# Layer norms with GpSimd sums and 1/std in PSUM, and five w_out blocks loaded from a bf16 scratch in DRAM

**Trace summary.** The page is one execution under the profiler, slowest core; times in us unless marked ns, Lnnn a source line. Parts: engine busy times, 40 slices in busy tenths (PEclk is TensorE's granted clock), DMA queues, the critical chain, the costliest instruction groups (busy, mean ns, idle before and its releaser), DMA issues.

```text
span 1340.1 us, 21639 instructions; the slowest of 8 cores (1328.8 to 1340.1 us)
## 1 busy us (share of the span) xinstructions
PE 1142.6 (85%) x7249; PEld 567.9 (42%) x7249; DVE 784.2 (59%) x1060; ACT 537.5 (40%) x865; POOL 347.2 (26%) x379
## 2 busy tenths in 40 slices
PE   0089979749999998897999768999999999999973
PEld 0034434215555544443344323444444444444452
DVE  1089968796888898884144523444344444434785
ACT  0077854215666666662145414401310320133454
POOL 1121142224556554551033312100000000000354
PEclk9999979869999999998999878999999999998987
DMA  9990056962766722128300060331221221210113
GB/s 228 222 173 8 1 120 188 289 226 47 104 108 101 116 43 52 37 48 202 117 1 1 1 110 1 45 51 33 35 45 33 39 41 32 47 34 3 63 64 125
DMA packets 32969, 108.29 MB, mean 81 GB/s; under 512 B 4080, under 2 KB 6768, under 8 KB 31584
## 3 DMA queue, kind: packets, MB, share of 16 engines
q0 software_dynamic: 17792, 45.56, 23.1%
q1 hardware_dynamic: 12768, 52.99, 12.1%
q10 hardware_dynamic: 2304, 8.39, 1.6%
HBM read 126.26 MB, written 26.21 MB: 114 GB/s over the span
## 4 chain that ended last, share of the span: by engine, by line
PE 52%; DVE 20%; DMA 9%; issue 9%; ACT 6%; POOL 1%; DVEq 0%; ACTq 0%; POOLq 0%; SPq 0%
PE PS L42 51%; DVE s_R L901 10%; DVE s_R L893 7%; ACT s_R L599 5%; DMA s_WR<-w_ada 5%; DMA s_WR<-w_out 3%; DMA nss<-s_R 1%; POOL s_U L1436 1%; DVE s_U L893 1%; DMA s_R<-sts 1%; DVE s_R L1016 1%; DVE s_U L898 1%; PE PS L446 1%; DMA s_WR<-w_up 1%; ACT s_U L599 0%
## 5 line engine op out<-in xcount | busy, mean ns | idle before, releaser
L42 PE MATMUL PS<-s_R,s_WR 128*128 128x512 bf16 (+2 forms) x3024 | 545.6, 339 | 23.6 <-DMA s_WR<-w_up 10.9
L42 PEld LDWEIGHTS PS<-s_R,s_WR 128*128 128x128 bf16 x3024 | 256.6, 99 | 308.2 <-issue 43.7
L42 PE MATMUL PS<-s_U,s_WR 128*128 128x512 bf16 (+1 forms) x1440 | 278.9, 339 | 20.6 <-ACT s_R L599 10.5
L901 DVE SCALAR_TENSOR_TENSOR s_R<-PS,s_mod,s_R 128x512 f32<-128x512 f32 (+1 forms) x168 | 121.1, 723 | 175.9 <-PE PS L42 163.1
L599 ACT ACTIVATE s_U<-PS 128x512 f32<-128x512 f32 (+1 forms) x160 | 78.2, 511 | 317.2 <-PE PS L42 312.1
L599 ACT ACTIVATE s_R<-PS 128x1024 f32<-128x1024 f32 (+4 forms) x207 | 151.5, 755 | 108.8 <-PE PS L42 47.8
L893 DVE TENSOR_TENSOR s_R<-PS,s_U 128x512 bf16<-128x512 f32 (+1 forms) x160 | 91.4, 586 | 155.0 <-ACT s_U L599 154.8
L42 PEld LDWEIGHTS PS<-s_U,s_WR 128*128 128x128 bf16 x1440 | 118.1, 98 | 142.3 <-issue 27.8
L1436 POOL TENSOR_TENSOR s_U<-s_U 128x512 f32<-128x512 f32 (+2 forms) x88 | 91.0, 1045 | 271.6 <-DVE s_U L893 271.6
L901 DVE SCALAR_TENSOR_TENSOR s_R<-s_R,s_vecs 128x1024 f32<-128x1024 f32 (+1 forms) x96 | 127.8, 1331 | 38.2 <-ACT s_R L599 33.9
L893 DVE TENSOR_TENSOR s_R<-PS,s_R 128x512 f32<-128x512 f32 (+1 forms) x162 | 122.1, 792 | 23.7 <-PE PS L42 15.8
(11 more groups left out here) (152 smaller groups left out, 843.5 us busy)
## 6 DMA issues: line engine op xcount, KB each, us to landing
s_R<-x SPq DMA_DIRECT2D x7, 2048.0 KB, 22.6
s_WR<-w_in POOLq DMA_DIRECT2D x36, 256.0 KB, 11.1
s_R<-sts SPq DMA_DIRECT2D x16, 512.0 KB, 7.3
zscr<-s_R ACTq DMA_DIRECT2D x16, 512.0 KB, 6.5
nss<-s_R SPq DMA_DIRECT2D x16, 512.0 KB, 4.9
s_WR<-w_ada POOLq DMA_DIRECT2D x32, 256.0 KB, 7.4
s_R<-zscr SPq DMA_DIRECT2D x16, 512.0 KB, 3.4
s_WR<-w_up POOLq DMA_DIRECT2D x16, 512.0 KB, 5.4
```

Of the source, the lines that this page charges most:

```text
L42: last = pe.matmul(out, lhsT=l, rhs=m, start=(i == 0), stop=(i == len(pairs) - 1))
L901: return dve.scalar_tensor_tensor(out=out, in0=in0, scalar=s, in1=in1, op0=op0, op1=op1)
```

**Old kernel.**

| | us |
|---|---|
| median of three runs | 1342.67 (1341.55 to 1344.48) |
| profiled execution, its own time | 1342.49 |
| span of its slowest core (core 3) | 1340.1 |
| spans of the 8 cores | 1328.8 to 1340.1 |
| busy on core 3: TensorE, VectorE, ScalarE, GpSimd | 1142.6, 784.2, 537.5, 347.2 |

**Computes.**

```
u    = x * (1 + scale1) + shift1
proj = u @ w_in                        # conv heads and Mamba-2 heads
m    = concat(y_conv, y_ssm) @ w_out   # 2048 -> 1024
x    = LayerNorm(alpha * x + (1 + gate1) * m)
v    = x * (1 + scale2) + shift2
x    = LayerNorm(alpha * x + (1 + gate2) * (relu(v @ w_up) ** 2 @ w_down))
```

**Modification.** It has three parts.

1. **w_out.** A DRAM tensor woutb of bf16 is added. In iterations 8 to 12 of the joined loop GpSimd issues a copy of a block of w_out into it, with the cast. After the loop it waits for all five copies and loads the five blocks from woutb, all in a row. Blocks 2 and 6 go to U instead of R2, so x_d[3] is loaded in one DMA without a wait.

2. **The norms.** GpSimd adds the eight groups of x (7 adds, `ln_sum`), and TensorE makes one f32 product of the sum. For the last tile of all GpSimd does 6 adds and TensorE two products. ScalarE squares the mean out of PSUM and writes 1/std into PSUM bank 7. VectorE does the variance in one instruction, and per group "c" (subtract the mean, read from bank 6, in place in x) and "s" (times 1/std, read from bank 7). `ln_adds` and `ln_shift` are gone; ScalarE's outputs follow "s". Banks 6 and 7 stay in use until a tile's last "s", so the next `ln_stats` waits for it (v_ln).

3. **The samples and the order.** The samples' eight groups of a projection go into one bank and are handled by whole instructions of 8 x 16 columns, with the norm all on VectorE (`ln_samples`). The norm of tile 2 moves into the last tile. The first w_up blocks are issued between GpSimd's adds of the last tile.

```diff
+    woutb_d = nc.dram_tensor("woutb", [8, 128, 2048], BF16, kind="Internal").ap()
...
+                if 8 <= c < 13:
+                    b = (5, 2, 6, 3, 7)[c - 8]
+                    pool.dma_start(out=woutb_d[b], in_=w_out_d[b]).then_inc(d_wc, 16)
...
+            pool.wait_ge(d_wc, 80)
+            pool.dma_start(out=U[:, 14336:16384], in_=woutb_d[5]).then_inc(d_u, 16)
+            pool.dma_start(out=U[:, 10240:12288], in_=woutb_d[2]).then_inc(d_wo[0], 16)
...
-            for p in range(4):
-                ln_adds(LN[0], p, ORDER1)
-            load_mlp(pool, 0, 5)
-            ln_adds(LN[0], 4, ORDER1)
-            load_mlp(pool, 5, 32)
-            for p in range(6):
-                ln_adds(LN[1], p, ORDER2)
+            def ln_sum(L, p, order, kks):
+                t0, n = order[p]
+                for kk in kks:
+                    pool.wait_ge(*(v_res, 120 + unit0(order, p) + kk + 1) if L is LN[1] else (L["v_x"], unit0(order, p) + kk + 1))
...
+                    pool.tensor_tensor(out=lsum[:, 0:n], in0=X1(0, t0, n) if kk == 1 else lsum[:, 0:n], in1=X1(kk, t0, n), op=ALU.add).then_inc(L["l_sum"], 1)
+            for p in range(3):
+                ln_sum(LN[0], p, ORDER1, range(1, 8))
+            ln_sum(LN[0], 4, ORDER1, (1, 2))
+            load_mlp(pool, 0, 2)
+            ln_sum(LN[0], 4, ORDER1, (3, 4))
+            load_mlp(pool, 2, 3)
+            ln_sum(LN[0], 4, ORDER1, (5, 6, 7))
+            load_mlp(pool, 3, 32)
+            for p in range(1, 5):
+                ln_sum(LN[1], p, ORDER2, range(1, 8))
+            ln_sum(LN[1], 5, ORDER2, range(1, 7))
...
             def ln_stats(L, p, order, split=False):
+                if p >= 1:
+                    pe.wait_ge(L["v_ln"], ln0(order, p))
...
+                    pe.wait_ge(L["l_sum"], sum0(order, p) + 7)
+                    pe.matmul(pb[6][:, 0:n], lhsT=ones, rhs=lsum[:, 0:n], start=True, stop=True).then_inc(L["p_mean"], 1)
+                    pe.wait_ge(L["a_lsq"], unit0(order, p) + 8)
...
             def ln_square(L, p, kk, order):
+                    if big_before(order, p):
+                        act.wait_ge(L["p_msq"], big_before(order, p))
...
             def ln_rstd(L, p, order):
+                A(lvar[:, 0:n], pb[6][:, 0:n], AF.Square, scale=2.0 ** -10).then_inc(L["a_rstd"], 1)
+                act.wait_ge(L["v_stat"], p + 1)
+                A(lvar[:, 0:n], lvar[:, 0:n], AF.Ln, bias=LN_EPS).then_inc(L["a_rstd"], 1)
+                act.wait_ge(L["a_rstd"], 3 * p + 2)
+                A(pb[7][:, 0:n], lvar[:, 0:n], AF.Exp, scale=-0.5).then_inc(L["a_rstd"], 1)
...
             def ln_moments(L, p, order):
+                dve.wait_ge(L["a_rstd"], 3 * p + 1)
+                dve.wait_ge(L["p_msq"], p + 1)
+                stt(var, pb[7][:, 0:n], 2.0 ** -10, var, ALU.mult, ALU.subtract).then_inc(L["v_stat"], 1)
...
+            def ln_norm(L, p, order, step):
+                if what == "c":
+                    stt(X, pb[6][:, 0:n], -(2.0 ** -10), X).then_inc(L["v_ln"], 1)
+                else:
...
+                    tt(lt1[kk % 4][:, 0:n], X, pb[7][:, 0:n], ALU.mult).then_inc(L["v_ln"], 1)
...
+        NORM = [("c", 0), ("c", 1), ("c", 2), ("s", 0), ("c", 3), ("s", 1), ("c", 4), ("s", 2), ("c", 5), ("s", 3), ("c", 6), ("s", 4), ("c", 7), ("s", 5), ("s", 6), ("s", 7)]
+        NORM_D = {1: NORM[0:1], 2: NORM[1:4], 3: NORM[4:6], 4: NORM[6:9], 5: NORM[9:12], 6: NORM[12:15], 7: NORM[15:16]}
+        NORM_DN = {2: NORM[0:3], 3: NORM[3:6], 4: NORM[6:8], 5: NORM[8:11], 6: NORM[11:14], 7: NORM[14:16]}
...
-            for i in range(4):
-                if i >= 2:
-                    sp.wait_ge(mm_o, 38)
-                sp.dma_start(out=R2[:, 4096 + i * 1024:5120 + i * 1024], in_=x_d[3][:, i * 1024:(i + 1) * 1024]).then_inc(d_xin[3] if i < 2 else d_x3, 16)
+            sp.dma_start(out=R2[:, 4096:8192], in_=x_d[3]).then_inc(d_xin[3], 16)
```

More of the change, by code:

```diff
@@ L513, in pe_program, with ln_stats @@
                 y_group(c, 1)
-            def ln_stats(L, p, order):
+            def ln_stats(L, p, order, split=False):
                 t0, n = order[p]
-                pe.wait_ge(*(v_res, 120 + 8 * (p + 1)) if L is LN[1] else (L["v_x"], 8 * (p + 1)))
                 if p >= 1:
[L519 to L522, removed]
@@ new lines, in ln_stats, with out_pairs @@
+                mm(pe, pb[7][:, 0:n], [(onesb[:], sqS[:, kk, :] if n == NS else sqt2[:, kk, 0:n]) for kk in range(8)]).then_inc(L["p_msq"], 1)
+            def out_pairs(kd, t0, n):
+                cb, cc = divmod(kd, 2)
+                return [(OUTB[cb, h][0][:, kk, cc * 128:(cc + 1) * 128], ymix[:, h * 8 + kk, t0:t0 + n]) for h in range(2) for kk in range(8)]
+            for p, (t0, n) in enumerate(ORDER1):
+                if n == NS:
+                    g = unit0(ORDER1, p)
+                    pe.wait_ge(s_dve, 10)
+                    pe.wait_ge(g_dve, 8)
+                    pe.wait_ge(LN[0]["v_x"], g - 5)
+                    for kd in range(8):
+                        last = mm(pe, bank_o(g)[:, kd * NS:(kd + 1) * NS], out_pairs(kd, t0, n))
+                    last.then_inc(mm_o, 1)
+                    ln_stats(LN[0], p - 1, ORDER1)
+                    continue
@@ L586, in pe_program @@
                     g = q * 40 + j
-                    if cc == 0 and j in (kd * 5, kd):
+                    if cc == 0 and t0 == 0:
                         pe.wait_ge(*loaded_m(b))
@@ new lines, in ln_norm @@
+            def ln_norm(L, p, order, step):
+                t0, n = order[p]
+                what, kk = step
+                X = X1(kk, t0, n)
+                if what == "c":
+                    stt(X, pb[6][:, 0:n], -(2.0 ** -10), X).then_inc(L["v_ln"], 1)
+                else:
+                    dve.wait_ge(L["v_ln"], ln0(order, p) + NORM.index(("c", kk)) + 1)
+                    if kk == 0:
+                        dve.wait_ge(L["a_rstd"], 3 * p + 3)
+                    done = sum(0 if m == NS else 8 for _, m in order[:p]) + kk - 3
+                    if done >= 1:
+                        dve.wait_ge(L["a_ln"], done * (2 if L is LN[0] else 1))
+                    tt(lt1[kk % 4][:, 0:n], X, pb[7][:, 0:n], ALU.mult).then_inc(L["v_ln"], 1)
```

309 lines of the change are left out of this document (172 added, 137 removed).

**Effect.** The edit saved 6.4% of the run time.

The changed kernel takes **1256.85 us** (median of three; 1256.66 to 1256.99), beside 1342.67 us for the kernel before on the same chip: a ratio of 0.9359, 95% interval 0.9338 to 0.9380. The forecast was 1254.2 us with a range of 1243 to 1273. Executions in which a whole die ran at a lower clock are left out of every median and ratio here.

The account below looks back on a forecast made before the run. TensorE was taken as half the chain of waits, short of full work in four stretches around the projections and norms. Gains 9.8 + 32 + 27 + 19.5 = 88.3 from 1342.5 gave 1254.2 us, range 1243 to 1273.

Parts of the forecast that it names:

- Part 1: Output projection up to its seventh group: loading w_out from a bf16 scratch gains 9.8 us, with ends 0 and 11.
- 10.8 x 1.5/3.8 + 2 = 6.3 us: Load of w_out block 5: without the cast it takes 6.3 us instead of 12.8, landing near 613 us.
- Rival A: w_out loads: bf16 loads cost as much as casting ones, the scratch gains 0, total 1264 us; chance 12%.
- Rival E: Scratch copies: DRAM to DRAM is slow and GpSimd waits before any load; 1422 us at 60 us each; chance 3%.
- Part 2: First norm, from the seventh projection group: 100.8 us of TensorE work against 134.0, gain 32 us (28 to 34).
- Part 3: Start of the up-projection: early w_up loads and shorter statistics, 37.5 against 65.8 us, gain 27 us (17 to 29).
- three waits of 2.6 us: Start of the up-projection: TensorE's waits at 823, 833 and 843 us do not come back.
- two small delays: Start of the up-projection: ScalarE's late outputs and statistics banks held by sample instructions cost 0.7 + 0.6 us.
- Part 4: Second norm and tail: 1.6 + 13.0 + 6.2 less 1.3 for the clock, gain 19.5 us (8 to 25).
- rival D: Second norm: TensorE paces the two full tiles, 16.4 us in place of 19.2 each, total 1249 us; chance 8%.
- Rival B: Second norm: VectorE instructions with statistics in PSUM are slower, 0.75 us apart, total 1266 us; chance 10%.
- 1306 ns: VectorE's scale with both operands in SBUF: mean time beside GpSimd's adds; reading 1/std from PSUM should not wait.

Follow-up runs that it names:

- e1: Changed kernel with SyncE issuing the first 2 MB of x only after w_out block 5 has landed: 0.9318 of the kernel before.
- e10: e1 without the bf16 scratch, the five w_out blocks loaded in float32 and cast on the way: 0.9346 of the kernel before, median 1249.83 us.
- e4: Changed kernel with the norms' f32 sum back on TensorE as eight products, without GpSimd's adds: 0.9774 of the kernel before.
- e5: Changed kernel with all w_up loads issued behind GpSimd's adds of the last tile: 1264.43 us, 0.9449 of the kernel before.
- e7: Changed kernel with ScalarE's 1/std chain of the second norm ahead of the next tile's first squares: 0.9362 of the kernel before.
- e11: Changed kernel with the moves of e1 and e7, and the second norm's statistics and variance behind a tile's third group: 1242.87 us, 0.9282 of the kernel before.
- e6: Changed kernel with the second norm's 1/std written to SBUF and read there, not in PSUM: 0.9474 of the kernel before.
- e15: e11 run again, on one chip with the changed kernel and e14: 1241.51 us, 0.9270 of the kernel before.
- e14: e11 without the bf16 scratch for w_out: 1242.11 us, 0.9282 of the kernel before.

**Why the prediction came out as it did.**

**Part 1 was wrong, in the landing of block 5.** The step "10.8 x 1.5/3.8 + 2 = 6.3 us, so it lands near 613" took all but 2 of the 12.8 us as the block's own work and cut them in proportion to its price. They were mostly turns given to x's packets: without the cast the block landed after 12.6 us, hardly sooner, the wait stayed at 5.4, and only the second wait, for the last block, went. The gain up to the seventh group was 3.1 us between the two cores read and 3.0 as a mean of eight, not 9.8. The price in that step was right (from 590 to 660 us 2.62 MB at 10.6% of 70 us, 2.8 us a MB, or 1.5 a block). The 6.3 us themselves are near what e1 has, 5.9 on its core 0, but by luck: in e10 the block with the cast lands after 6.7 on the same core, so with x out of the way the cast is worth 1 us or so of the landing, not half of it. The copies cost nothing in the joined loop, as said: the first projection group starts at 605.6 us before and 605.5 after, over the cores. Rival A, in which a load without a cast is no cheaper, gave nearly this part's result by another mechanism, and is false. Rival E is out too: each copy landed 5.2 to 9.1 us after its issue, and GpSimd's idle time before the first load, 1.33 us in the changed kernel as in the row of e1 above, was ended by TensorE and not by a copy.

**Part 2 was right.** From the seventh group to the samples' statistics it took 102.55 us; the prediction's 100.8 and 1.2 are 102.0. The gain of 31.4 lies at 32. e4 shows the term behind it: three sums of 6.0 us back on TensorE bring 17 of it back.

**Part 3 was right.** 37.0 us from there to the 24th group, where 38.8 were predicted, and 28.8 gained, not 27. e5 shows 11.5 us of it to be the early issue, and e4 6.0 to be the statistics. The three waits of 2.6 us are gone as well, but no run brings them back by themselves. The two small delays are there, 1.00 us for ScalarE's output and 0.31 for VectorE, together the 1.3 of the sum. TensorE's rows:

```profile
749.56 1.89 PE L42 MATMUL PS<-s_R,s_WR 128*128 128x512 bf16 x8 [1.00 <-ACT s_R L647]
751.76 1.10 PE L538 MATMUL PS<-s_U,s_cst 128*128 128x512 f32 x2 [0.31 <-DVE s_R L960]
```

**Part 4 came to its sum with terms that were off both ways.** It gained 19.7 us to ScalarE's last output, predicted 19.5. The two full tiles, 19.2 each by the sum, took 19.29 and 19.36, and by their order of steps: rival D is out, and e7 and e11 show that the squares and the mean's square do stand in that loop, and what it takes to get to D's 16.4. The two half tiles took 18.8 and 12.8, not 17.5 and 12.0. In both the statistics ran in part or whole at the lower of TensorE's two levels (a granted clock of 0.61 from 1207.6 to 1212.0 and 0.50 from 1226.5 to 1229.3), and they stand in the chain: 2.05 us for a product that takes 1.10 and 2.65 for 1.89 in the first, and in the second the squares' products took 1.91 us where before has 1.04. The tail took 10.85, not 9.1: its statistics are two f32 products (four instructions) and eight bf16 ones at that level, 3.7 us instead of 1.4. Against that, the samples' part ahead of the tiles was 19.2, not 22.2, as the kernel before ran it on core 3 at a clock of 0.86 and the changed one on core 7 at 1.00; over the eight cores that part shrank from 22.0 to 19.9, so 2.1, close to the 1.6 predicted. So it is partly luck that the part's sum came out. Another 1.0 us came from the unchanged stretch, and 2.5 behind the last output.

**PSUM operands.** Rival B is false: the steps that read PSUM start 0.60 us apart and are 0.67 to 0.68 long, as long as those of e6 with both operands in SBUF and no add under way. So the row decides here, against the 62 cycles more that the Trainium skill has for a PSUM source (VectorE: DVE Perf Modes, TRN2 errata). The prediction said that a scale with an operand in PSUM would not wait for GpSimd, and e6 bears it out. It named the price of the SBUF form, 1306 ns, but did not set out what avoiding it is worth: 12 us.

**The sum.** 3.15 + 31.4 + 28.8 + 1.0 + 19.7 + 2.5 less the 1.97 by which the joined loop was later is 84.6 us, the difference of the two spans (1340.05 and 1255.45). The forecast had 88.3. The miss in part 1, 6.7 us, is larger than the total's 2.8 (1256.99 against 1254.2), as part 3 and the stretches to which the prediction gave no gain made up for some of it. That is luck: with part 1 alone put right the forecast would have been 1260.9.

**What is better than both.** Three moves of order, with no other work, take the changed kernel from 0.9359 to 0.9270 and 0.9282, some 1242 us. Without the scratch they do the same to 1.6 us or less by the ratios, 0.1 by the stretch.

**What to carry to other kernels.**

Before a load is made smaller, look at what was issued in the same microsecond on the other queue: a landing time is a share of two transfers, and a block that is wanted first has to be issued alone or ahead. When an engine paces a stretch and yet waits once a tile, the gain is in the loop of waits, found by writing down its steps in order. And where VectorE and GpSimd work side by side, a VectorE instruction with two f32 tensors in SBUF waits out an add of GpSimd that is under way; with one of them in PSUM it did not (e6).

**What the runs showed of the hardware.**

- Two queues in use at once got nearly the same number of packets (82 and 79 from 612 to 618), not of bytes (0.34 and 1.29 MB): 0.5 MB beside 2 MB landed after 12.6 us, and after 5.9 with the 2 MB held back (e1).
- A cast on the way costs DMA time (16.2% of the engines for 1.09 MB in 18 us without it, 34.2% for 0.84 MB in 18 us with it), but little of the kernel's time once the order is right: 2.1 us by the stretch between e1 and e10, 0.1 between e15 and e14.
- A VectorE product of two f32 tensors of 512 columns in SBUF is 0.68 us, and what is left of a GpSimd add that is under way and 0.55 us more beside one (up to 1.75); with one of the two in PSUM it is 0.67 beside the same adds.
- A wait of TensorE costs more than its length: after 9.63 us of idle in e5, 2.9 us more went on the lower clock.
